# Silu of the convolved input as x/(1+exp(-x)), tile by tile inside the second attention

## The diff under test

The Silu is computed as x/(1+exp(-x)). Four units after each `xm` chunk ScalarE writes exp(-x) of the convolved tile over the `xm` buffer, and VectorE adds 1, takes the reciprocal and multiplies it into `E`. In the last turn of the loop ScalarE makes the high parts of tiles 0 and 1 ahead of the last copy of transposed weights; the last side chunk is copied out between the later high parts.

```diff
@@ store_side (ScalarE)
-                        act.wait_ge(s("conv"), k - 1)
+                        act.wait_ge(s("xc_ready"), k - 1)
@@ the loop of units (ScalarE)
+                if i == UNITS:
+                    for kt in range(2):
+                        act.wait_ge(s("xc_ready"), kt + 1)
+                        split_hi(5, kt, E[:, kt, :])
                 if i:
                     mixed_out(i - 1)
-                if i == UNITS - 1:
-                    for kt in range(KT):
-                        act.wait_ge(s("conv"), kt + 1)
-                        A_(E[:, kt, :], E[:, kt, :], ACT.Silu).then_inc(s("xc_ready"), 1)
-                if i < UNITS:
+                if i - 4 in XM_AT:
+                    k = XM_AT.index(i - 4)
+                    act.wait_ge(s("conv"), k + 1)
+                    A_(xm_t[k % 2], E[:, k, :], ACT.Exp, scale=-1.0).then_inc(s("xc_exp"), 1)
+                if i < UNITS - 1:
                     act.wait_ge(chunk_done, C_SIDE + i + 1)
                     store_side(i, bank[6][:, :])
...
-            for kt in range(KT):
+            for kt in range(2, KT):
                 act.wait_ge(s("xc_ready"), kt + 1)
                 split_hi(5, kt, E[:, kt, :])
+                if kt == 3:
+                    store_side(UNITS - 1, bank[6][:, :])
@@ the loop of units (VectorE), behind the convolutions of tile k
+                    if i == at + 4:
+                        e = xm_t[k % 2]
+                        dve.wait_ge(s("xc_exp"), k + 1)
+                        link(V.tensor_scalar(e, e, 1.0, None, ALU.add))
+                        link(V.reciprocal(e, e))
+                        V.tensor_tensor(E[:, k, :], E[:, k, :], e, ALU.mult).then_inc(s("xc_ready"), 1)
```

## The program it belongs to

```python
def mlstm_branch(xm, o_pre, conv_w, conv_b, w_mq, w_mk, w_mv, w_if, b_if, ml_skip, g_mlnorm):
    xc = jax.nn.silu(causal_conv(xm, conv_w, conv_b))
    xch = xc.reshape(B, S, H, Dh)
    q = jnp.einsum('bshd,hde->bhse', xch, w_mq)
    k = jnp.einsum('bshd,hde->bhse', xch, w_mk)
    ...
    y = (hn + ml_skip.reshape(H, Dh) * xch) * jax.nn.sigmoid(o_pre).reshape(B, S, H, Dh)
```

```python
        s = jnp.einsum('bqhcd,bkhd->bchqk', qi, k) * scale
        p = jax.nn.softmax(jnp.where(mask, s, -jnp.inf), axis=-1)
        a = p[:, 0] - lam * p[:, 1]
        return jnp.einsum('bhqk,bkhd->bqhd', a, v)
```

## Where the time went without the edit

| | |
|---|---|
| time, median of 3 runs | 2015.9 us (2014.96 to 2016.14) |
| span of the profiled execution | 2012.8 us |
| TensorE busy | 1962.5 us, 97% |
| VectorE busy | 1144.1 us, 57% |
| ScalarE busy | 786.4 us, 39% |
| chain that ended last | TensorE 89%, VectorE 5%, ScalarE 3% |
| 1213 to 1386 us (most of the second attention) | TensorE busy 171.3 us, VectorE 105.8, ScalarE 99.5; granted TensorE clock 1.00 |
| 1386 to 1395 us (its end and the start of the query projection) | TensorE busy 5.57 us; granted clock 0.81 |
| table load ahead of the attention's exponential (L982) | 8 times, 1283 ns each |
| Silus of unit 31 (L993) | a table load of 1283 ns at 1383.81, then 8 of 612 ns from 1385.11 |

### Its profile

The page is one execution under the profiler, slowest core; times in us unless marked ns, Lnnn a source line. Parts: engine busy times, 40 slices in busy tenths (PEclk is TensorE's granted clock), DMA queues, the critical chain, the costliest instruction groups (busy, mean ns, idle before and its releaser), DMA issues.

```text
span 2012.8 us, 25489 instructions
## 1 busy us (share of the span) xinstructions
PE 1962.5 (97%) x9512; PEld 1572.4 (78%) x9512; DVE 1144.1 (57%) x1762; ACT 786.4 (39%) x1330; POOL 366.4 (18%) x298
## 2 busy tenths in 40 slices
PE   8999999999999999999999999999999999999998
PEld 6876678888887788888788877777677788888887
DVE  7566667667666655353564266665635755444444
ACT  7436442223225222222332345557756442222223
POOL 3000039999100694000000000000001000000000
PEclk9999999999999999999999999999999999999999
DMA  6320246666322664323245433323126423333331
GB/s 167 89 70 22 62 139 204 203 201 206 122 84 75 177 204 130 104 86 102 84 136 124 120 115 109 107 94 126 55 87 195 121 77 101 88 104 88 100 98 59
DMA packets 274989, 233.12 MB, mean 116 GB/s; under 512 B 16631, under 2 KB 248442, under 8 KB 274368
## 3 DMA queue, kind: packets, MB, share of 16 engines
q1 hardware_dynamic: 255792, 166.29, 28.3%
q0 software_dynamic: 17488, 60.36, 9.5%
q10 hardware_dynamic: 1632, 5.45, 1.1%
HBM read 214.95 MB, written 12.58 MB: 113 GB/s over the span
## 4 chain that ended last, share of the span: by engine, by line
PE 89%; DVE 5%; ACT 3%; issue 1%; DMA 1%; ACTq 0%; DVEq 0%; POOLq 0%
PE bank L1138 25%; PE bank L1140 24%; PE bank L1139 24%; PE bank L1144 2%; PE bank L1145 2%; DVE wlo L1925 1%; PE bank L1684 1%; PE bank L1701 1%; PE bank L1586 1%; PE bank L1842 1%; PE bank L1825 1%; PE bank L1355 1%; PE bank L1194 1%; PE bank L1507 1%; PE bank L1403 1%
## 5 line engine op out<-in xcount | busy, mean ns | idle before, releaser
L1138 PE MATMUL bank<-xhi,whi 128*128 128x512 f32 x1680 | 666.5, 397 | 5.5 <-PE bank L1701 2.4
L1140 PE MATMUL bank<-xhi,wlo 128*128 128x512 f32 x1680 | 656.4, 391 | 0.0
L1139 PE MATMUL bank<-xlo,whi 128*128 128x512 f32 x1680 | 655.3, 390 | 0.0
L1925 DVE TENSOR_TENSOR wlo<-stage,whi 128x1024 fp32r<-128x1024 f32 x309 | 406.4, 1326 | 207.7 <-ACT whi L564 207.3
L564 ACT ACTIVATE whi<-stage 128x1024 fp32r<-128x1024 f32 x309 | 321.2, 1051 | 403.3 <-PE bank L1140 365.0
L1138 PEld LDWEIGHTS bank<-xhi,whi 128*128 128x128 f32 x1680 | 316.3, 188 | 76.8 <-issue 9.9
L1140 PEld LDWEIGHTS bank<-xhi,wlo 128*128 128x128 f32 x1680 | 316.0, 188 | 68.1
L1139 PEld LDWEIGHTS bank<-xlo,whi 128*128 128x128 f32 x1680 | 316.4, 188 | 63.4
L2316 DVE SCALAR_TENSOR_TENSOR H<-bank,sc,H 128x512 f32<-128x512 f32 x304 | 217.9, 747 | 78.4 <-PE bank L1140 76.6
L1138 PE MATMUL bank<-hidhi,whi 128*128 128x512 f32 x532 | 209.5, 394 | 0.0
L1140 PE MATMUL bank<-hidhi,wlo 128*128 128x512 f32 x532 | 208.4, 392 | 0.0
(11 more groups left out here) (447 smaller groups left out, 2072.5 us busy)
## 6 DMA issues: line engine op xcount, KB each, us to landing
arena<-in_w_ada POOLq DMA_DIRECT2D x72, 512.0 KB, 4.0
stage<-in_w_in SPq DMA_DIRECT2D x71, 512.0 KB, 3.9
stage<-in_w_ff SPq DMA_DIRECT2D x64, 512.0 KB, 4.5
stage<-in_w_gate SPq DMA_DIRECT2D x44, 512.0 KB, 4.5
stage<-in_w_up SPq DMA_DIRECT2D x44, 512.0 KB, 3.9
stage<-in_w_down SPq DMA_DIRECT2D x44, 512.0 KB, 3.8
arena<-arena ACTq DMA_DIRECT2D x16, 256.0 KB, 5.4
stage<-in_w_proj_a SPq DMA_DIRECT2D x8, 512.0 KB, 4.1
```

Source lines behind the costliest of these rows:

```text
L1138: mm(out, sh, mh, start=start, stop=False, **kw)
L1139: mm(out, sh, ml, start=False, stop=False, **kw)
L1140: return mm(out, sl, mh, start=False, stop=stop, **kw)
L1925: V.tensor_tensor(wlo[:, static % SPLITS, :], stage[:, static % STAGES, :], whi[:, static % SPLITS, :].bitcast(F32), ALU.subtract).then_in ...
```

## Forecast, written ahead of the run

The prediction took TensorE as never stopping in the second attention and VectorE's serial chain as having almost no room beside it. Sum: 2015.9 + 29 - 2.5 - 1.3 = 2041 us; predicted 2040 us, range 2023 to 2050.

## Timing with the edit

Slower: a run takes 1.6% more time than it did.

The changed kernel took 2047.94 us (median; 2041.73 to 2052.21 in four runs) beside 2016.02 us for the kernel before: a recorded ratio of 1.0165, 95% interval 1.015 to 1.018 (the medians by themselves give 1.0158). The change makes the kernel 32 us slower.

What follows compares the result with a forecast made beforehand.

Steps and rivals of the forecast that it cites:

- The price of the wide reciprocal: On VectorE in the second attention, a reciprocal over 512 columns was estimated at 3.3 us, within 4.5 us a tile.
- the strongest way to a faster kernel: Wide reciprocal costs 0.5 us and the lag stays inside the weights' lead: 2012.5 us; chance of faster by over 0.2%: 0.11.
- What would be recovered in the loop: In the second attention, 3.7 us of VectorE's waits and about 2.6 us of table loads come off the added 36 us.
- 3.7 us in which VectorE had waited for scores: VectorE's waits for scores in the second attention, 3.7 us in all, were to be recovered.
- 2.6 us of table loads: In units 9 and 21 the new exponential loads the table (1.28 us) in place of the next unit: about 2.6 us recovered.
- the forecast 29: Last scaled weights come about 30 us later, of which 29 us reach TensorE at the end of the second attention.
- What would come back at the end: Between last transposes and last value product, work removed from ScalarE gives back 2.5 us, and perhaps 1.3 us of matmuls.
- 2.5 us for the order of ScalarE's work: TensorE waited 3.13 us for the copy behind the last transposes; the copy alone takes 0.6, so 2.5 us come back.
- 1.3 us for matmuls at half clock: At the attention's end, perhaps 1.3 us comes back from matmuls at half clock after TensorE's idle time.
- The cushion: The 4 to 5 us by which the scaled weights lead their transposes, inside which VectorE's lag might stay.

## Afterwards

### Why the prediction was right

The prediction was 2040 us (2023 to 2050) with 0.81 for slower; the kernel took 2047.94 beside 2016.02, so it became 32 us slower where 24 was forecast, near the upper end of the range (two of its four times, 2050.3 and 2052.21, lie beyond it). Direction and mechanism held, and the result is not owed to errors that cancel: two terms of the sum were too kind, both the same way.

**The main cause.** Eight times VectorE does an addition, a reciprocal and a product over 512 columns, 35.7 us in all and 26.8 of it the reciprocals, at a place in its order where the next attention unit's reduction waits behind them. VectorE's units are a serial chain through ScalarE and were as long as TensorE's, although VectorE was busy only 61% of the time in question (105.7 of 172.6 us, from the end of unit 9's scaling of the attention weights, the last before the change acts, to the end of unit 31's). With these operations alone added to the kernel before, the time rose by 1.61% (1.44 to 1.78); the whole change gives 1.65%. With the reciprocals alone left out of the changed kernel the rise was gone (1.0007, 0.9997 to 1.0017). With the same operations moved into the time in which VectorE waits for ScalarE in each unit, the kernel took 2009.02 us against 2013.16 (0.9985, 0.9973 to 0.9997). So the main cause is neither the amount of VectorE work nor the exponentials, but the long operations' place in the chain. In the kernel with moved operations the reciprocal was also cut into two halves; how much of the recovery is owed to the cutting by itself is not shown. With the exponentials alone the kernel was not slower (0.9987, 0.9976 to 0.9999).

**The price of the wide reciprocal: right.** It was worked out as 3.3 us from reciprocals of 8 and 16 columns (204 and 253 ns, 6.1 ns a column), and measured 3.353 us. The halves of 256 columns took 1.75 us, so a column costs 1.60 / 256 = 6.3 ns. The Trainium skill (page "VectorE: DVE Perf Modes", section "First, the fixed hardware budget") says that the reciprocal is an iterative divide with a repeat count of 8. It gives no time; in this trace the reciprocal took 4.8 times as long as the product over the same columns (692 ns) and 8.0 times as long as the addition (421 ns), so the count alone would not have priced it. Reckoning the reciprocal like any other operation, 0.5 us, was the strongest way to a faster kernel, and it failed on this point. (The 2012.5 us named for that way should have been 2015.9 - 2.5 - 1.3 = 2012.1.)

**What would be recovered in the loop: too much.** The prediction took off 3.7 us in which VectorE had waited for scores and 2.6 us of table loads. Measured from the end of unit 9's scaling to the end of unit 31's, VectorE was idle 66.9 us before and 67.3 after: in total nothing was recovered, and the last transposes came 34.5 us later instead of the forecast 29.

The table loads moved as forecast, in units 9 and 21, from the next unit's exponential to the new one. But VectorE needs the new exponential too: it waited 2.7 us for it, in just these two units, while its wait for ScalarE's high part fell by 1.6 us. The prediction counted the load that went and not the wait that came.

The wait for scores fell only from 4.2 to 2.9 us. Those 2.9 us are two waits, of 1.85 and 1.01 us, in the units in which TensorE had just stood still for 5.15 and 5.01 us, waiting for VectorE's normalised group of four heads, and then ran at a granted clock of 0.50. The first nine projection matmuls behind the 5.15 us took 3.98 us and the next nine 2.15, so the scores came late. With the reciprocals left out TensorE waited for these groups only 2.6 us in all, and VectorE's wait for scores did go to nothing, as forecast; there 8.0 us of added work cost only 4.4 us. That the clock is what kept the 2.9 us is read from these rows; no run tested it by itself.

**What would come back at the end: too much for this kernel.** The prediction took off 2.5 us for the order of ScalarE's work and 1.3 us for matmuls at half clock. The first came: TensorE's wait for the copy of the last transposed weights fell from 3.13 to 0.69 us. The second went the other way. TensorE had waited 1.20 us for the late weights, the granted clock was 0.53 from 1425.49 to 1429.59, the last transposes took 0.99 us instead of 0.60 and the eight matmuls of the last value product 2.07 instead of 1.24. So from the last transposes to the first query matmul the kernel got back 1.2 us (4.05 us instead of 5.28), and the first nine query matmuls took 3.53 us where they had taken 3.45. Both terms were right for a kernel whose weights come in time: with the VectorE work moved into its waits the same piece took 1386.49 - 1383.74 = 2.75 us, 2.5 less than before, and the first nine query matmuls 2.16 us, 1.3 less. The forecast had added gains of a punctual kernel to the losses of a late one.

**The cushion.** The prediction's way to the other side counted on 4 to 5 us by which the scaled weights lead their transposes. A nearer deadline was not seen: the normalised group of four heads is needed by TensorE in the unit in which VectorE makes it. Five of TensorE's waits were there, 16.6 us in all and up to 5.2 us each.

What stays open is the exact worth of the new order at the end by itself. The two kernels that show a gain, the one with the exponentials alone and the one with the moved operations, have intervals of 0.01% to 0.24% and 0.03% to 0.27%, and the trace puts 2.5 us of it between the last transposes and the first query matmul.

### What to carry to other kernels

An engine that is busy 61% of a stretch can be without room, when its idle time lies inside a chain that it shares with another engine: compare its idle time that ends with its partner (57.1 us here) with the part that ends with the engine that sets the pace (4.2 us). Here 35.0 us of new work behind the chain's last operation cost 35.4 us, and 32.9 us of the same work ahead of the wait inside it, in two halves, cost 0.8 us. A gain that a forecast takes from an engine's idle time or clock holds only if that engine still arrives in time. An operation that has been run only over few columns is priced by the slope between two widths, not by its shortest time.

### What the runs showed of the hardware

A VectorE reciprocal over 128x512 fp32 elements took 3353 ns and over 128x256 1750 ns, beside 158 ns over 128x2: 6.3 ns a column, where the fp32 product over 128x512 took 692 ns. TensorE's granted clock between the ends of unit 9's and unit 31's scaling was 1.00 before the change and 0.96 with it, where TensorE had waits of up to 5 us. The four transposes behind the wait of 5.01 us took 1.12 us, and the granted clock was 0.50 from 1367.85 to 1370.90; behind one of 2.48 us they took 0.66, at 1.00 from 1406.27 to 1409.00:

```profile
1367.85 1.12 PE L1720 MATMUL bank<-ident,gg 128*128 128x128 f32 x4 [5.01 <-DVE gg L2450]
...
1406.27 0.66 PE L1720 MATMUL bank<-ident,gg 128*128 128x128 f32 x4 [2.48 <-DVE gg L2450]
```

The length of the wait does not settle it. Behind 2.55 us, at 1291.92 of the same kernel, the transposes took 0.66 us and the matmuls that followed ran at half clock (0.58 on average from 1291.92 to 1296.00). With the VectorE operations added to the kernel before, they took 1.11 us behind a wait of only 2.54 us:

```profile
1283.30 1.11 PE L1714 MATMUL bank<-ident,gg 128*128 128x128 f32 x4 [2.54 <-DVE gg L2444]
```
